# Gated DeltaNet layer: the triangular inversion begins with blocks of 8 and merges in four levels

## The edit

`BLK` is 8 instead of 16. The blocks are inverted on 64 partitions in 7 steps of at most 16 elements. The merges have four levels, to 16, 32, 64 and 128. On the two lowest ones TensorE and VectorE work in the four diagonal groups of 32 rows and 32 columns; each product has 16 columns, and each evacuation is four operations of 32 partitions. The fills are divided anew, and so is VectorE's order among the merges.

```diff
-BLK = 16
+BLK = 8
...
+        def low_half(m, b, w):
+            return m[:, :, b:b + 32].rearrange("p c (q h w) -> p c q h w", h=2, w=w)[:, :, :, 0, :]
+        def high_half(m, b, w):
+            return m[:, :, b:b + 32].rearrange("p c (q h w) -> p c q h w", h=2, w=w)[:, :, :, 1, :]
+        def small_blocks(b, at, w):
+            return b[:, at:at + NCH * 16].rearrange("p (c q w) -> p c q w", c=NCH, w=w)
...
-        FILLS = (((12, 12), (10, 14), (6, 2)), 16, ((8, 8, 6), (8, 8, 6), (2, 2, 6), (2, 2, 6)), 8)
+        FILLS = (((8, 8), (8, 8), (6, 10), (6, 2)), 16, ((8, 8, 6), (8, 8, 6), (2, 2, 6), (2, 2, 6)), 8)
...
-        BASE_STEPS = (((), (0, 8), (8, 11), (11, 15), ()), ((0, 3), (6, 9), (9, 11), (11, 15), (3, 6)))
+        BASE_STEPS = (((), (0, 3), (3, 5), (5, 7), ()), ((0, 2), (4, 6), (6, 7), (), (2, 4)))
...
             def merge_p(u, lv):
...
+                at, w = (lv % 2) * DV, BLK << lv
                 for c in range(NCH):
-                    if lv == 0:
+                    if lv < 2:
                         for b in range(0, P, 32):
-                            mm = nc.tensor.matmul(bank[5][b:b + 32, c * BLK:(c + 1) * BLK], nmat[:, c, b:b + 32],
-                                                  tm[:, c, b:b + BLK], start=True, stop=True)
+                            mm = nc.tensor.matmul(small_blocks(bank[5], at, w)[b:b + 32, c, :, :], nmat[:, c, b:b + 32],
+                                                  low_half(tm, b, w)[:, c, :, :], start=True, stop=True)
...
             def merge_d(u, lv):
...
-                    if lv == 0:
+                    if lv < 2:
                         for b in range(0, P, 32):
-                            mm = nc.tensor.matmul(halves(bank[4], lv)[b:b + 32, c, :, :], pm[:, lv, c, b:b + 32], u_odd,
-                                                  start=True, stop=True)
+                            mm = nc.tensor.matmul(small_blocks(bank[4], 0, w)[b:b + 32, c, :, :], pm[:, lv, c, b:b + 32],
+                                                  high_half(u_fin, b, w)[:, c, :, :], start=True, stop=True)
...
             def merge_p_out(u, lv):
...
+                if lv < 2:
+                    for b in range(0, P, 32):
+                        mask = pair_mask[b:b + 32, lv, b // 2:b // 2 + 16].rearrange("p (q w) -> p q w", w=w)
+                        i = nc.vector.tensor_tensor(low_half(pm[:, lv, :, :], b, w)[b:b + 32, :, :, :],
+                                                    small_blocks(bank[5], at, w)[b:b + 32, :, :, :],
+                                                    mask.unsqueeze(1).to_broadcast([32, NCH, 16 // w, w]), ALU.mult)
...
             def merge_d_out(u, lv):
                 w = BLK << lv
                 passed(dve, "merge_d", u, lv + 1)
                 if lv < 2:
+                    for b in range(0, P, 32):
+                        u_odd = high_half(u_fin, b, w)[b:b + 32, :, :, :]
+                        i = nc.vector.tensor_tensor(u_odd, u_odd, small_blocks(bank[4], 0, w)[b:b + 32, :, :, :],
+                                                    ALU.subtract)
...
+                if lv < 3:
                     passed(dve, "u_merged", u, lv + 1)
-                    if lv == 0:
+                    if lv < 2:
                         i = nc.vector.transpose(tm.rearrange("p c t -> p (c t)"), u_fin.rearrange("p c t -> p (c t)"))
...
                 if not first:
                     silu(u - 1, 4, cvv[:, 0, :])
-                    conv(u - 1, other, hd, 3, range(0, 1))
                 merge_d_out(u, 0)
                 if not first:
+                    conv(u - 1, other, hd, 3, range(0, 1))
+                merge_p_out(u, 1)
+                if not first:
                     conv(u - 1, other, hd, 3, range(1, 3))
-                merge_p_out(u, 1)
                 if first:
                     gate_wo(hd, 0)
+                merge_d_out(u, 1)
                 if not last:
-                    conv(u, par, nxt, 0)
+                    conv(u, par, nxt, 0, range(0, 1))
+                merge_p_out(u, 2)
+                if not last:
+                    conv(u, par, nxt, 0, range(1, 3))
                 silu(u - 1, 5, cvv[:, 1, :])
                 if par == 0:
                     gate_wo(hd, 1)
-                merge_d_out(u, 1)
+                merge_d_out(u, 2)
...
```

More of the change, by code:

```diff
@@ L66, in build @@
         after = sb("after", [P, P])
-        pair_mask = sb("pair_mask", [P, 2, P])
+        pair_mask = sb("pair_mask", [P, 3, 64])
         diag_mask = sb("diag_mask", [P, P])
@@ L100, in build @@
         cvv = part(2048, 1024, to="p (m t) -> p m t", m=2)
-        blk_tmp = work[0:NBLK * NCH, 3072:3328].rearrange("p (i j) -> p i j", i=BLK)
-        t_comp = part(3328, 64, to="p (c w) -> p c w", c=NCH)
+        blk_tmp = work[0:NBLK * NCH, 3072:3072 + BLK * BLK].rearrange("p (i j) -> p i j", i=BLK)
+        t_comp = part(3328, NCH * BLK, to="p (c w) -> p c w", c=NCH)
         junk_b = part(3456, P)
-        blk_n = work[0:NBLK * NCH, 3584:3840].rearrange("p (i j) -> p i j", i=BLK)
+        blk_n = work[0:NBLK * NCH, 3584:3584 + BLK * BLK].rearrange("p (i j) -> p i j", i=BLK)
         junk = part(3840, 256)
@@ L114, in build @@
         g_upto = part(10240, 512, to="p (c t) -> p c t", c=NCH)
-        blk_y = work[0:NBLK * NCH, 10240:10496].rearrange("p (i j) -> p i j", i=BLK)
-        blk_diag = work[0:NBLK * NCH, 10240:10496:BLK + 1]
+        blk_y = work[0:NBLK * NCH, 10240:10240 + BLK * BLK].rearrange("p (i j) -> p i j", i=BLK)
+        blk_diag = work[0:NBLK * NCH, 10240:10240 + BLK * BLK:BLK + 1]
         r_rhs = part(10752, DV)
@@ L156, in build @@
             q_turned=1, qk_done=1, q_squared=4, q_eps_done=1, attn_done=1, v_turned=1, v_scaled=4,
-            base_step=32, t_spread=1, t_done=1,
-            merge_p=3, merge_p_out=3, merge_d=3, u_merged=3, t_turned=2,
+            base_step=2 * BLK, t_spread=1, t_done=1,
+            merge_p=4, merge_p_out=4, merge_d=4, u_merged=4, t_turned=3,
             ks_done=4, qs_done=4, r_done=4, qs_scaled=4, x_done=4, x_out=4,
@@ L248, in build @@
         t_rows = bass.AP(t_dram.tensor, 0, [[BLK, P], [P * BLK, NCH], [1, BLK]])
[L250 to L254, removed]
-        FILLS = (((12, 12), (10, 14), (6, 2)), 16, ((8, 8, 6), (8, 8, 6), (2, 2, 6), (2, 2, 6)), 8)
-        FILL_LAST = (((6, 6), (6, 6), (4, 4)), 6, ((4, 4, 2), (0, 0, 0), (0, 0, 0), (0, 0, 0)), 0)
-        FILL_FIRST = (((6, 4), (6, 4), (2, 2)), 0, FILLS[2], FILLS[3])
+        def low_half(m, b, w):
[5 more added lines that the diff above has]
+        FILLS = (((8, 8), (8, 8), (6, 10), (6, 2)), 16, ((8, 8, 6), (8, 8, 6), (2, 2, 6), (2, 2, 6)), 8)
+        FILL_LAST = (((4, 4), (4, 4), (4, 4), (4, 4)), 6, ((4, 4, 2), (0, 0, 0), (0, 0, 0), (0, 0, 0)), 0)
+        FILL_FIRST = (((4, 4), (4, 4), (2, 2), (2, 2)), 0, FILLS[2], FILLS[3])
         BEGUN = 2 * MM
-        BASE_STEPS = (((), (0, 8), (8, 11), (11, 15), ()), ((0, 3), (6, 9), (9, 11), (11, 15), (3, 6)))
+        BASE_STEPS = (((), (0, 3), (3, 5), (5, 7), ()), ((0, 2), (4, 6), (6, 7), (), (2, 4)))
         def out_bank(c, n, last):
@@ L486, in merge_p @@
                     passed(pe, "t_turned", u, lv)
+                at, w = (lv % 2) * DV, BLK << lv
                 for c in range(NCH):
-                    if lv == 0:
+                    if lv < 2:
                         for b in range(0, P, 32):
-                            mm = nc.tensor.matmul(bank[5][b:b + 32, c * BLK:(c + 1) * BLK], nmat[:, c, b:b + 32],
-                                                  tm[:, c, b:b + BLK], start=True, stop=True)
-                    elif lv == 1:
+                            mm = nc.tensor.matmul(small_blocks(bank[5], at, w)[b:b + 32, c, :, :], nmat[:, c, b:b + 32],
+                                                  low_half(tm, b, w)[:, c, :, :], start=True, stop=True)
+                    elif lv == 2:
                         for b in (0, 64):
-                            mm = nc.tensor.matmul(bank[5][b + 32:b + 64, DV + c * 32:DV + (c + 1) * 32],
+                            mm = nc.tensor.matmul(bank[5][b + 32:b + 64, c * 32:(c + 1) * 32],
                                                   nmat[:, c, b + 32:b + 64], tm[:, c, b:b + 32], start=True, stop=True)
                     else:
-                        mm = nc.tensor.matmul(bank[5][64:P, c * 64:(c + 1) * 64], nmat[:, c, 64:P], tm[:, c, 0:64],
-                                              start=True, stop=True)
+                        mm = nc.tensor.matmul(bank[5][64:P, DV + c * 64:DV + (c + 1) * 64], nmat[:, c, 64:P],
+                                              tm[:, c, 0:64], start=True, stop=True)
                 mm.then_inc(S["merge_p"], 1)
@@ L504, in merge_d @@
                     passed(pe, "t_done", u, 1)
+                w = BLK << lv
                 for c in range(NCH):
-                    u_odd = pairs(u_fin, lv)[:, c, :, 1, :]
-                    if lv == 0:
+                    if lv < 2:
```

(64 more changed lines are left out.)

## What the kernel has to compute

```python
decay = jnp.exp(jnp.where(incl, rel, -jnp.inf))
kb = k * beta[..., None]
A = jnp.where(strict, jnp.einsum('bhnid,bhnjd->bhnij', kb, k) * decay, 0.0)
tri = A + jnp.eye(C, dtype=A.dtype)
rhs = jnp.concatenate([v * beta[..., None], kb * jnp.exp(gc)[..., None]], axis=-1)
sol = lax.linalg.triangular_solve(tri, rhs, left_side=True, lower=True, unit_diagonal=True)
```

## Baseline

| | |
|---|---|
| median of the timed runs | 1109.21 us |
| the profiled execution | 1107.77 us, span 1106.0 us |
| TensorE matmuls busy | 1047.4 us (95%) |
| VectorE busy | 788.9 us (71%), 1697 instructions |
| ScalarE, GpSimd busy | 509.8 us (46%), 531.4 us (48%) |
| chain that ended last | PE 77%, DVE 13%, issue 4% |
| merges of one even unit, 611 to 632 us | of 21.00 us PE busy 20.54, DVE 17.39 |
| merges of one odd unit, 552.4 to 568 us | of 15.60 us PE busy 15.40, DVE 10.48 |

### One profiled run, no edit

How to read it: one execution, slowest core, us unless ns; L and a number is a source line. 1 busy time by engine, 2 the same in 40 slices (tenths; PEclk the granted TensorE clock), 3 DMA queues, 4 the chain that set the end, 5 groups by cost and what they waited for, 6 DMA issues and landing times.

```text
span 1106.0 us, 20946 instructions
## 1 busy us (share of the span) xinstructions
PE 1047.4 (95%) x6396; PEld 839.2 (76%) x6396; DVE 788.9 (71%) x1697; ACT 509.8 (46%) x1262; POOL 531.4 (48%) x750
## 2 busy tenths in 40 slices
PE   3897799999999999999999999999999999999996
PEld 3765587878778787877878787887878787887864
DVE  4778486695768687695858778585867858585866
ACT  3663434435353544445443543545344443544353
POOL 2242553546444753455444653546445553447424
PEclk9898799999999999999999999999999999999999
DMA  9922231223122221314122231213212141212212
GB/s 317 325 87 71 58 85 45 69 60 87 47 64 58 76 69 41 86 40 106 41 68 60 62 81 41 68 44 91 71 49 58 58 106 41 68 41 82 64 58 114
DMA packets 142200, 87.32 MB, mean 79 GB/s; under 512 B 21270, under 2 KB 136632, under 8 KB 142136
## 3 DMA queue, kind: packets, MB, share of 16 engines
q1 hardware_dynamic: 142136, 86.68, 28.1%
HBM read 77.76 MB, written 8.91 MB: 78 GB/s over the span
## 4 chain that ended last, share of the span: by engine, by line
PE 77%; DVE 13%; issue 4%; ACT 2%; DMA 1%; POOL 1%; SPq 1%; DVEq 0%; POOLq 0%; ACTq 0%
PE bank L429 37%; PE bank L544 16%; DVE work L1001 5%; PE bank L576 3%; PE bank L588 3%; PE bank L580 2%; PE bank L598 2%; PE bank L601 2%; DVE y L1026 2%; PE bank L626 2%; PE bank L444 1%; PE bank L525 1%; PE bank L477 1%; DVE work L1008 1%; PE bank L451 1%
## 5 line engine op out<-in xcount | busy, mean ns | idle before, releaser
L1434 POOL TENSOR_TENSOR w_lo<-w_raw,w_hi 128x256 fp32r<-128x256 f32 x384 | 306.4, 828 | 257.3 <-ACT w_hi L723 257.3
L429 PE MATMUL bank<-h_hi,w_hi 128*128 128x512 f32 x760 | 334.0, 439 | 5.3 <-ACT w_hi L723 5.3
L429 PE MATMUL bank<-h_lo,w_hi 128*128 128x512 f32 x760 | 300.7, 396 | 0.0
L429 PE MATMUL bank<-h_hi,w_lo 128*128 128x512 f32 x760 | 205.0, 401 | 0.0
L1001 DVE SCALAR_TENSOR_TENSOR work<-pre,cw,work 128x512 f32<-128x512 f32 x192 | 172.3, 897 | 10.8 <-ACT work L750 2.9
L429 PEld LDWEIGHTS bank<-h_hi,w_hi 128*128 128x128 f32 x760 | 144.1, 190 | 40.5 <-ACT w_hi L723 5.8
L429 PEld LDWEIGHTS bank<-h_lo,w_hi 128*128 128x128 f32 x760 | 144.7, 190 | 30.2 <-issue 3.8
L429 PEld LDWEIGHTS bank<-h_hi,w_lo 128*128 128x128 f32 x760 | 143.0, 188 | 31.0 <-issue 1.0
L1477 POOL TENSOR_TENSOR og_lo<-work,og_hi 128x256 fp32r<-128x256 f32 x62 | 45.7, 737 | 211.4 <-ACT og_hi L805 211.4
L544 PE MATMUL bank<-wo_hi,og_hi 128*128 128x512 f32 x248 | 110.2, 445 | 4.0 <-DVE y L1026 4.0
L1026 DVE SCALAR_TENSOR_TENSOR y<-bank,o_rs,y 128x512 f32<-128x512 f32 x128 | 89.9, 745 | 22.5 <-PE bank L544 21.9
(11 more groups left out here) (189 smaller groups left out, 1682.0 us busy)
## 6 DMA issues: line engine op xcount, KB each, us to landing
w_raw<-in_gdn_w_in SPq DMA_DIRECT2D x96, 512.0 KB, 4.0
work<-in_ada_w SPq DMA_DIRECT2D x8, 1024.0 KB, 9.6
w_raw<-in_gdn_w_out SPq DMA_DIRECT2D x16, 512.0 KB, 3.4
y<-in_x SPq DMA_DIRECT2D x8, 512.0 KB, 9.1
work<-in_ada_w SPq DMA_DIRECT2D x8, 512.0 KB, 5.6
n_dram<-work SPq DMA_DIRECT2D x16, 256.0 KB, 2.3
out<-y SPq DMA_DIRECT2D x7, 512.0 KB, 2.7
work<-in_ada_b SPq DMA_DIRECT2D x1, 512.0 KB, 5.2
```

The source lines that it names most:

```text
L429: mm = nc.tensor.matmul(bank[m % 2][:, :], w[:, m % 2, k, :], h[:, k, half, :], start=(r == 0), stop=(r == MM - 1))
L1434: i = nc.gpsimd.tensor_tensor(w_lo[:, k % 2, j:j + 2, :], w_raw_k[:, k % 2, j:j + 2, :], w_hi[:, k % 2, j:j + 2, :].bitcast(F32), ALU.subt ...
```

## Measured

The edit cost 4.7% of the run time.

The changed kernel takes 1161.37 us (median; 1159.1 to 1163.74) against 1109.32 us for the kernel before in the same comparison: a ratio of 1.047, 95% interval 1.0447 to 1.0492. That is 52 us more, where 33 had been forecast. The profiled execution has a span of 1157.4 us, for 1106.0 before; TensorE's busy time rose by 22.7 us only (1070.1 for 1047.4), so more than half of the loss is time in which TensorE had no matmul at work.

What follows compares the result with a forecast made beforehand. TensorE, busy 95% of the span, was taken to bound the steady state. From 1109 us, 11 of added TensorE work and 30 of new waits for VectorE, less 8 gained, gave 1142 us, range 1114 to 1158.

Steps and rivals of the forecast that it cites:

- 1109 + 11 + 30 - 8: Whole kernel: time before, plus TensorE's added work, plus new waits for VectorE, minus the gain; 1142 us.
- TensorE's own work: Lowest merge levels: two levels with 16 columns in four groups add 0.7 us a unit, 11 us in sixteen.
- VectorE's new waits: Merges: more evacuations and a transpose make TensorE wait 2.5 us in even, 1.3 us in odd units, some 30 us.
- the shorter inversion: Inversion on VectorE: nearly 7 us a unit go, but only some 8 us of the kernel's time return.
- Seven steps: Inversion on VectorE: fourteen operations at an estimated 0.15 us, about 2 us a unit, where fifteen steps cost 8.9 us.
- the claim that it buys nothing under the chunk loop: Chunk loop: VectorE's inversion is off TensorE's path there, so the nearly 7 us a unit come from a non-limiting engine.
- the 5 us at the start and 3 at the ends of units: Unit 0's one-piece inversion returns 5 us once; the few waits at unit ends return perhaps 3 us in all.
- TensorE hardly waits: Chunk loop: TensorE, busy 95% of the span, hardly waits while VectorE runs the inversion.

## Afterwards

### Why the prediction was wrong

The forecast was 1142 us with a range of 1114 to 1158; the kernel took 1161.4. The direction was right. The step that failed is the sum itself: "1109 + 11 + 30 - 8" (TensorE's own work, VectorE's new waits, the shorter inversion) has no term for the code, so the jump back of a longer loop is put at nothing.

**The missing term: 23 us at the loops' jumps.** The work runs in 16 units; TensorE and VectorE each have a loop of two units with seven turns, six jumps back, and an odd unit stands behind each jump. The change puts 128 more matmuls into each turn of TensorE's loop, 900 for 772. Up to then TensorE loaded the loop's code in the first turn and no more (14 packets on its instruction queue, none between 283 and 1059 us); now it loads code all the way (76 packets), its branch back takes 3.4 us at the median for 0.2, and at every jump it stops twice, for 0.8 to 1.3 and 1.3 to 1.8 us, with half the clock granted afterwards in three of six turns. Issuing the smallest matmuls of the kernel before twice, with nothing of the change in it, brought the same 76 packets and 42.8 us, of which the matmuls themselves explain at most 13. With TensorE's loop written out, so that nothing jumps, the changed kernel took 1149.0 us, 12.4 less. A second stop then came out: VectorE, too, stands for 1.5 us at its own jump, before the change as well. Before, twelve matmuls of the next projections (the fills between the merges), 2.94 us, covered nearly all of it; eight, 2.04 us, do not. With both loops written out the kernel took 1138.5 us. So the main cause of the measured loss is the loops' jumps, with 22.9 of the 52 us; of the other 29, about 12 are TensorE's own work, and most of the rest, by subtraction 17 (19 if the gain of some 2 us is counted back), is waiting for VectorE in the merges. That 1138.5 lies close to the forecast of 1142 is in part luck, since two terms of the sum were off in opposite directions: the waits were put in some 12 us too high, and the gain some 6.

The Trainium skill, "Runtime: NRT & Kernel Launch", section "Instruction fetch mechanics", says that TensorE's instruction memory holds 2048 instructions, that it is refilled in blocks of 16 KiB, ahead and in sequence, and that a taken branch out of the window forces a fetch. The blocks agree with the trace (16,384 bytes a packet), and so does the fetch at a branch (3.4 us at the median). The section's "current 2-page window", in which the target of a branch must lie, does not agree, since two blocks of 256 instructions are far less than this loop had even before the change: a loop of 1641 recorded instructions ran its six further turns with no packet on that queue. Nor did a loop of 1895 stay, which is under the 2048; where between 1641 and 1895 the limit lies no run here shows.

**VectorE's waits in the merges: right in kind, too large in number for the loop.** The forecast was 2.5 us in even and 1.3 us in odd units, about 30 us, since each evacuation on the low levels (VectorE's copy of a group of products out of TensorE's banks) becomes four operations, and one more level comes with two evacuations and a transpose. With VectorE evacuating only one of the four groups, and TensorE's loop written out in both kernels, the time fell by 22.1 us. That includes about half of the odd units' wait at VectorE's jump (5.8 us for 11.1), and nearly 4 us in the last unit, most of them a spell at half clock; this unit has few fills, and the forecast did not treat it apart. Without any jump, odd units take 64.15 us and even ones 65.97; against 63.61 for a unit with no such waits, that is 0.5 and 2.4 us, and of the latter 0.4 us stood before the change (63.23 us against 62.81). So it is 0.5 us where 1.3 were forecast, and 2.0 where 2.5 were.

**TensorE's own work: right.** Forecast 0.7 us a unit; measured 0.8 us (63.61 us, with one group of four evacuated, against 62.81 before in unit 1, where there is neither a jump nor a wait in the merges), some 12 us in all.

**The gain: mis-sized both ways.** Seven steps were to cost about 2 us a unit, at 0.15 us an operation; they cost 74.9 us in 16 units, 4.7 us each, since the operations average 0.38 and 0.29 us. This mattered little, because the claim that it buys nothing under the chunk loop held: with 7 of 15 steps left in the kernel before, VectorE's busy time fell by 61 us and the time by 5.1 us, 4.0 of them in unit 0, most of that half clock. Of the 5 us at the start and 3 at the ends of units that had been put in, the changed kernel shows 0.5 us at the first merge (106.6 for 107.2 us), where TensorE had waited only 1.2 us for the inversion, and 1.5 us in unit 0 (63.51 for 65.01), no more than what it loses less at half clock there (5.1 us for 6.8); the waits at the ends of units stayed as they were (3.9 us for 4.0).

Beyond the sum, one thing was read too lightly. Of "TensorE hardly waits" it followed that a small addition costs its own length. But the fills that hid VectorE's stop at the jump were themselves part of what the change cut up, and a wait that does not show may be one that is only just covered.

### What to carry to other kernels

Count the instructions of a loop's body before adding small ones to a full engine: look at the instruction queue's packets in the profile, and if they cease in the loop, ask whether they still will. When one stop is taken away, look at the same place again before booking the gain, since another engine's may lie under it. Time taken from an engine that the bound one does not wait for is worth nothing, and each new exchange between the two costs its evacuations and a cut in what fills the gap.

### What the runs showed of the hardware that was not expected

- A loop of 1641 recorded instructions on TensorE fetched no code after its first turn; with 1895 (or 1897, with the same number of matmuls by mere repetition) five packets of 16 KiB came in each unit.
- Straight-line code that is fetched all along cost TensorE no stop: with its loop written out, 60 packets came and no wait without a releaser was left. At a jump back TensorE stopped 0.8 to 1.3 us and again 1.3 to 1.8 us in the changed kernel, 0.8 to 1.2 and 2.2 to 2.5 us in the kernel before with its smallest matmuls issued twice.
- The branch of TensorE's loop took 0.21 us at the median where the loop's code stayed, and 3.38 and 3.33 us where it was fetched again.
- VectorE stood about 1.5 us at each jump of its loop, before the change as after; with the loop written out the stop was gone.
- A group of 32 small matmuls with weights of 32 columns took 0.38 us until the next instruction's start, whether its moving operand came in one piece or in two pieces of 8 columns.
- A VectorE operation on 32 partitions with 64 elements each, read from PSUM, took 0.22 us; one on 128 partitions with 256 elements each 0.42 us.
